# Expert weights in 2 MB parts round a ring of nine slots, with two gather buffers, in a two-layer trunk on one core

## The chip, the cores and the metric

The kernel runs on one core of a Trainium2 chip. The metric is the device time of one execution in microseconds. TensorE (PE) multiplies and writes to PSUM banks; VectorE (DVE) and ScalarE (ACT) take results out of PSUM; GpSimd (POOL) issues indirect transfers (gathers and scatters by row numbers) beside its own arithmetic; SyncE (SP) issues all plain transfers. Each of these engines works through its own list of instructions in order, and they wait for each other on semaphores. All data is float32.

## What is computed

Two sequences of 256 tokens (512 tokens, 1024 wide) go through two layers with shared weights. Layer 0 mixes with a gated DeltaNet and a Hyena convolution, layer 1 with windowed attention. Behind each mixer stands a mixture of experts: one of four groups by a softmax, then two of the group's eight experts.

```python
def hier_moe(h, w_group, w_expert, w_gate, w_up, w_down):
    ...
    for g in range(N_GROUPS):
        hg = silu(einsum('td,edf->tef', t, w_gate[g])) * einsum('td,edf->tef', t, w_up[g])
        out = out + einsum('tef,efd->td', hg * comb[:, g, :, None], w_down[g])

for layer in range(2):
    x = x + mixer(rmsnorm(x, norm_mix[layer]))
    x = x + hier_moe(rmsnorm(x, norm_ffn[layer]), ...)
y = rmsnorm(x, norm_final)
```

The weights of a layer's experts are 96 MB (100.7 million bytes): per expert 1024 x 512 for gate and up together, and 256 x 1024 for down.

## The kernel before

Experts are taken in 16 pairs. Each expert has 64 rows, so a pair is a tile of 128 rows: the tokens that chose the first expert in the upper half, those of the second in the lower, unused rows skipped by a bounds check. Which token stands in which row is worked out behind the router: POOL scatters token numbers into a table in HBM (L1753, eight transfers), SP reads it back (L431), PE transposes it and DVE makes of it `gat_i` and `sca_i`, a column of row numbers for each pair.

The loop over the pairs e runs on all engines at once (e + 1 and e - 1 in it mean neighbours):

- **PE**, per step e: gate/up products of pair e (L814, 32 matmuls over eight blocks of the 1024 rows), transposes of the activations of e - 1 (L866), transposes of the gathered tokens of e + 1 (L848), down products of e - 1 (L822, 16 matmuls).
- **ACT and DVE**: each copies half of the transposed tokens (L1168, L1570); ACT does the silu (L1174) and copies transposed activations (L1178), DVE multiplies with the up half (L1574); each copies half of y (L1184, L1580).
- **POOL**: `gather` (L1760) brings the tokens of a pair from `h_dram` into one of four buffers `xg`; `scatter` (L1764) writes y to `yk_dram`. Before each of them POOL copies the pair's column of row numbers into a small tile (L1774 or L1788 for gathers, L1781 for scatters) and waits for that copy.
- **SP** (L417 to L444): weights lie in two buffers `gu` (4 MB, gate and up of a pair) and two `dn` (2 MB). For each pair it waits until the gate/up products two pairs earlier have been done, issues the 4 MB load, waits for the down products, issues the 2 MB load.

On POOL the order of a step is

```python
pool.wait_ge(e_T, e + (B + 1))          # tokens of e transposed: its buffer is free
gather(e + 4, j, gcur[:, j:j + 1])
pool.wait_ge(e_ya, e + (B + 1))         # both halves of y of pair e copied
pool.wait_ge(e_yd, e + (B + 1))
scatter(e, j, scur[:, j:j + 1])
```

so the gather of a pair e + 5 stands behind the scatter of pair e. The loops are written with `Fori` over groups of four pairs; the first and the last four are written out, and the waits inside the loop compare with registers.

Ahead of layer 0's loop SP issues `gu[0]` when the mixer's output is gated (L471), then the stores of h (L420), then `dn[0]`, `gu[1]` and `dn[1]`. Ahead of layer 1's loop `gu[0]` and both `dn` are loaded behind the attention's projection (L479, L481) and `gu[1]` behind the stores of h (L427). The attention's three weight tiles `aw` are loaded at and behind the end of layer 0's loop (L444, L474), and its output weights `wo1` behind them (L476). Behind a loop SP waits for all scatters, loads y back beside X (`YK`, L467), and DVE adds it with the routing weights.

Everything lies in one tile `arena` of 101 units of 2 KB per partition; the names are views of it, and a view may be reused as soon as the last reader of the one before is done.

Of the kernel before, what the change touches and what calls it, by code (L numbers as in the profile page):

```python
# [125 lines left out]
def trunk_program(nc, x_in, gains, pconst, mconst, dconst, params, w_in, w_ab, w_out0, w_qkv, w_out1,  # L126
# [5 lines left out]
    with ctx:  # L132
# [27 lines left out]
        gu = [units(18 + 16 * s, 16).rearrange("p (h k n) -> p h k n", h=2, k=KT) for s in range(2)]  # L160
        dn = [units(50 + 8 * s, 8).rearrange("p (h f n) -> p h f n", h=2, f=FE // P) for s in range(2)]
# [42 lines left out]
        def c4(a, half=0):  # L204
# [23 lines left out]
        wo1 = units(34, 16).rearrange("p (k n) -> p k n", k=KT)  # L228
        wo = [lambda k: wo0[k // 4][:, k % 4, :], lambda k: wo1[:, k, :]]

        aw = [units(a, 8).rearrange("p (k n) -> p k n", k=KT) for a in (18, 26, 50)]
        QT = units(66, 8).rearrange("p (m t) -> p m t", m=8)
        KTT = units(74, 2).rearrange("p (m t) -> p m t", m=2)
        V = units(76, 2).rearrange("p (t n) -> p t n", t=NT)
        SC = [units(78 + s).rearrange("p (h k) -> p h k", h=2) for s in range(4)]
        PT = [units(82 + 2 * s, 2).rearrange("p (j h q) -> p j h q", j=2, h=4) for s in range(2)]
        negd = units(90).rearrange("p (b k) -> p b k", b=2)
        OT = units(91, 8).rearrange("p (m t) -> p m t", m=8)

        HTOK = [units(a, 8).rearrange("p (t d) -> p t d", t=NT) for a in (54, 42, 66, 66, 66)]  # L240
        GAIN = [units(a, 2) for a in (62, 50, 86, 86, 86)]
        JUNK = [units(a, 2) for a in (64, 52, 88, 88, 88)]
        xg = [units(66 + 2 * s, 2) for s in range(4)]
        xgT = [units(78 + 2 * s, 2).rearrange("p (k t) -> p k t", k=KT) for s in range(2)]
        yt = [units(74 + 2 * s, 2) for s in range(2)]
        sil = [units(88)[:, 256 * s:256 * s + 256] for s in range(2)]
        act_h = [units(89)[:, 256 * s:256 * s + 256] for s in range(2)]
        actT = [units(90)[:, 256 * s:256 * s + 256].rearrange("p (j t) -> p j t", j=2) for s in range(2)]
        YK = units(66, 16).rearrange("p (n d) -> p n d", n=8)
# [15 lines left out]
        rt = units(94, 4)  # L265
# [17 lines left out]
        gcur = sb("gcur", [P, 4], u32)  # L283
        scur = sb("scur", [P, 4], u32)
# [30 lines left out]
        e_cg, e_cs = sem("gather_ids_copied"), sem("scatter_ids_copied")  # L315
# [23 lines left out]
        w_gs, w_ds = sems("gate_up_loaded", 2), sems("down_loaded", 2)  # L339
        e_xg = sems("expert_gathered", 4)  # L340
        e_T, e_xa, e_xd = sem("exp_transposed"), sem("exp_xT_a_copied"), sem("exp_xT_d_copied")
        e_GU, e_si, e_ac = sem("exp_gate_up"), sem("exp_silu"), sem("exp_act")
        e_HT, e_aT, e_D, e_ya, e_yd = (sem(n) for n in (
            "exp_act_transposed", "exp_actT_copied", "exp_down", "exp_y_a_copied", "exp_y_d_copied"))
# [44 lines left out]
        def _(sp):  # L389
# [27 lines left out]
            def moe_loads(L):  # L417
# [3 lines left out]

                sp.dma_start(GAIN[2 * L + 2], gains[2 * L + 2, :, :]).then_inc(ld_gain, 16)
                if L == 0:
                    sp.dma_start(dn[0], w_dn[L, 0, :, :]).then_inc(w_ds[0], 16)
                    sp.wait_ge(r_hd, 16 * NT)
                    sp.wait_ge(s_tr, 16)
                sp.dma_start(gu[1], w_gu[L, 1, :, :]).then_inc(w_gs[1], 16)  # L427
                if L == 0:
                    sp.dma_start(dn[1], w_dn[L, 1, :, :]).then_inc(w_ds[1], 16)
# [3 lines left out]
                B = NPAIR * L  # L433
                with sp.Fori(0, NPAIR // 2 - 1) as i:
                    for j in range(2):
                        g_src = w_gu[L, bass.ds(sp.snap(i * 2 + (j + 2)), 1), :, :].rearrange("o p n -> (o p) n")
                        d_src = w_dn[L, bass.ds(sp.snap(i * 2 + (j + 2)), 1), :, :].rearrange("o p n -> (o p) n")
                        sp.wait_ge(e_GU, i * 2 + (j + 1 + B))
                        sp.dma_start(gu[j], g_src).then_inc(w_gs[j], 16)
                        sp.wait_ge(e_D, i * 2 + (j + 1 + B))  # L440
                        sp.dma_start(dn[j], d_src).then_inc(w_ds[j], 16)
                if L == 0:
                    sp.wait_ge(e_GU, NPAIR - 1)
                    sp.dma_start(aw[0], w_qkv[0, :, :, :]).then_inc(ld_wc[0], 16)  # L444
# [4 lines left out]
                with sp.If(more > CAP):  # L449
                    sp.wait_ge(e_D, NPAIR * (L + 1))  # L450
                    sp.dma_start(gu[1], w_gu[L, 0, :, :]).then_inc(o["w"], 16)
                    sp.dma_start(dn[1], w_dn[L, 0, :, :]).then_inc(o["w"], 16)
                    for r in range(1, ROUNDS):
                        lo = 1 if r == 1 else 0
                        with sp.Fori(lo, NPAIR) as e:
                            g_src = w_gu[L, bass.ds(e, 1), :, :].rearrange("o p n -> (o p) n")
                            d_src = w_dn[L, bass.ds(e, 1), :, :].rearrange("o p n -> (o p) n")
# [34 lines left out]
        def _(pe):  # L492
# [333 lines left out]
            def moe(L):  # L826
# [63 lines left out]
                with pe.Fori(1, NPAIR // 4 - 1) as i:  # L890
                    four(i)
# [1012 lines left out]
```

## Time and profile before

| what | value |
|---|---|
| median of 3 runs | 1483.5 us (1482.18 to 1484.44) |
| the profiled execution, its own time | 1488.28 us |
| its span, first to last instruction | 1486.0 us |
| PE busy | 1201.8 us (81%) |
| DVE, ACT, POOL busy | 398.4, 286.8, 223.5 us |
| moved by DMA | 273.16 MB, mean 184 GB/s |
| chain that ended last | PE 62%, DMA 21%, DVE 9%, issue 4% |

The profiled execution's own time is the span with what lies around it. The chain is followed back from the last instruction, at each step to what released it; its shares say which engines' work stood one behind the other. A busy share over the whole span mixes stages with different limits, so the rows below are mostly of single stages.

### The profile page before, as it was taken

The numbers are of one execution on the slowest core, as the hardware profiler recorded it, in microseconds if no ns is written. First come the engines' busy times: TensorE is split into PE (matmuls) and PEld (weight loads), VectorE is DVE, ScalarE is ACT, GpSimd is POOL, SyncE is SP. The second block draws the span as 40 slices with busy tenths as digits, with TensorE's granted clock in tenths as the row PEclk, the third lists the DMA queues.
The fourth block names the chain that finished last, engine by engine and source line by source line (L and its number), as shares of the span: only waits on it lengthen the run. The fifth ranks groups of instructions, "written<-read, shape, count | busy, mean of one in ns | idle before, by whom it ended". The sixth has DMA issues, their size and how long they took to land.

```text
span 1486.0 us, 16153 instructions
## 1 busy us (share of the span) xinstructions
PE 1201.8 (81%) x6574; PEld 626.4 (42%) x6574; DVE 398.4 (27%) x851; ACT 286.8 (19%) x641; POOL 223.5 (15%) x285
## 2 busy tenths in 40 slices
PE   6999999987998794678877648989899297777771
PEld 3444446566998353223332214464445232322220
DVE  2512211437634212110111022049911210000014
ACT  3111112033130211011111112026621011111112
POOL 0000000536820001111111000013300311111000
PEclk9999998988998896798999878989999598888996
DMA  9111100000002316499999965041001369999974
GB/s 361 57 57 57 58 0 0 0 0 2 4 31 87 131 43 255 146 393 401 408 413 395 392 241 215 1 192 53 1 15 43 141 262 416 402 399 404 388 301 187
DMA packets 27882, 273.16 MB, mean 184 GB/s; under 512 B 7649, under 2 KB 8673, under 8 KB 17761
## 3 DMA queue, kind: packets, MB, share of 16 engines
q1 hardware_dynamic: 18080, 255.33, 42.1%
q0 software_dynamic: 9728, 16.81, 3.1%
q8 instruction: 52, 0.85, 0.2%
q14 instruction: 22, 0.17, 0.0%
HBM read 265.68 MB, written 23.21 MB: 194 GB/s over the span
## 4 chain that ended last, share of the span: by engine, by line
PE 62%; DMA 21%; DVE 9%; issue 4%; POOL 1%; ACT 1%; SPq 1%; DVEq 0%; POOLq 0%; ACTq 0%
DMA arena<-w_gu_dram 18%; PE bank L558 13%; PE bank L814 11%; PE bank L796 8%; PE bank L938 5%; PE bank L822 4%; PE bank L641 4%; PE bank L599 2%; PE bank L606 2%; DVE arena L1645 1%; DVE mx L1648 1%; PE bank L848 1%; PE bank L542 1%; PE bank L501 1%; DMA arena<-yk_dram 1%
## 5 line engine op out<-in xcount | busy, mean ns | idle before, releaser
L814 PE MATMUL bank<-arena 128*64 128x512 f32 x1024 | 269.5, 687 | 108.5 <-DMA arena<-w_gu_dram 104.7
L814 PEld LDWEIGHTS bank<-arena 128*64 128x64 f32 x1024 | 89.0, 157 | 286.3 <-issue 231.2
L558 PE MATMUL bank<-arena 128*128 128x512 f32 x448 | 194.7, 594 | 0.9 <-ACT arena L1036 0.9
L558 PEld LDWEIGHTS bank<-arena 128*128 128x128 f32 x448 | 84.9, 190 | 107.8 <-issue 106.7
L796 PE MATMUL bank<-arena 128*128 128x512 f32 x256 | 114.7, 605 | 7.8 <-DVE arena L1487 7.1
L822 PE MATMUL bank<-arena 128*64 128x512 f32 x512 | 116.9, 599 | 2.2 <-ACT arena L1178 2.2
L1574 DVE TENSOR_TENSOR arena<-arena,bank 128x256 f32<-128x256 f32 x32 | 13.5, 421 | 367.3 <-ACT arena L1174 367.3
L1174 ACT ACTIVATE arena<-bank 128x256 f32<-128x256 f32 x32 | 12.3, 383 | 357.2 <-PE bank L814 357.2
L796 PEld LDWEIGHTS bank<-arena 128*128 128x128 f32 x256 | 48.8, 194 | 66.3 <-issue 56.7
L641 PE MATMUL bank<-arena 64*64 64x64 f32 x1920 | 63.5, 229 | 9.4 <-POOL arena L1710 6.1
L1781 POOL COPY scur<-arena 128x1 uint32 (+1 forms) x32 | 5.8, 182 | 426.6 <-DVE arena L1580 426.6
L938 PE MATMUL bank<-arena 128*128 128x512 f32 x160 | 68.9, 593 | 0.8 <-ACT arena L1036 0.8
L641 PEld LDWEIGHTS bank<-arena 64*64 64x64 f32 x1920 | 61.9, 144 | 11.6 <-POOL arena L1710 7.9
L822 PEld LDWEIGHTS bank<-arena 128*64 128x64 f32 x512 | 34.3, 137 | 62.3 <-issue 59.2
L1824 POOL TENSOR_TENSOR arena<-arena,den 128x512 f32<-128x512 f32 x32 | 33.3, 1039 | 170.7 <-DVE den L1657 169.0
L1335 DVE SCALAR_TENSOR_TENSOR arena<-bank,parm,arena 128x510 f32<-128x510 f32 x24 | 18.0, 748 | 143.4 <-ACT arena L1069 143.4
L1753 POOL DMA_INDIRECT tab_dram<-arena,rowi x16 | 15.6, 973 | 259.7 <-DVE rowi L1558 255.4
L501 PE MATMUL bank<-arena 128*128 128x128 f32 x128 | 20.5, 326 | 39.4 <-DVE arena L1293 35.1
L1697 POOL TENSOR_TENSOR arena<-arena 128x512 f32<-128x512 f32 x8 | 10.2, 1269 | 271.0 <-DVE arena L1371 271.0
L1580 DVE COPY arena<-bank 128x512 f32<-128x512 f32 x32 | 22.1, 692 | 98.1 <-PE bank L822 98.1
L938 PEld LDWEIGHTS bank<-arena 128*128 128x128 f32 x160 | 30.4, 191 | 38.7 <-issue 37.7
L848 PE MATMUL bank<-arena 128*128 128x128 f32 x256 | 35.1, 283 | 11.6 <-DMA arena<-h_dram,gcur 11.6
(230 smaller groups left out, 1443.2 us busy)
## 6 DMA issues: line engine op xcount, KB each, us to landing
arena<-w_gu_dram SPq DMA_DIRECT2D x32, 4096.0 KB, 19.1
arena<-w_dn_dram SPq DMA_DIRECT2D x32, 2048.0 KB, 10.4
arena<-w_in_dram SPq DMA_DIRECT2D x7, 2048.0 KB, 7.9
arena<-yk_dram SPq DMA_DIRECT2D x16, 512.0 KB, 7.5
arena<-w_qkv_dram SPq DMA_DIRECT2D x3, 2048.0 KB, 15.4
arena<-w_out_dram SPq DMA_DIRECT2D x2, 2048.0 KB, 11.0
h_dram<-arena SPq DMA_DIRECT2D x8, 512.0 KB, 2.6
arena<-w_out_dram SPq DMA_DIRECT2D x1, 4096.0 KB, 27.4
```

What stands on the lines that cost most here:

```text
L501: i = tr(pb[4 * (t % 2) + half][:, k * P:(k + 1) * P], HTOK[n][:, t, (4 * half + k) * P:(4 * half + k + 1) * P], ident)
L558: i = mm(pb[m % 4][:, :], wchunk[c % 3][:, k, (m % 4) * P:(m % 4 + 1) * P], HT[:, k, :], start=(k == 0), stop=(k == KT - 1))
L599: q = mm(pb[4 + 2 * (u % 2) + ri][:, :], F[:, i, f * P:(f + 1) * P], UT[:, b, i, :], start=(i == 0), stop=(i == 1))
L606: i = mm(pb[c][:, b * SEQ:(b + 1) * SEQ], YF[:, b, f, c * P:(c + 1) * P], G[:, f, :], start=(f == 0), stop=(f == 3))
L641: i = mm(bank[rows, h * CHUNK:(h + 1) * CHUNK], lhsT[rows, h, :], rhs(rows, h), start=True, stop=True)
L796: i = mm(pb[2 + n % 2][:, :], oT(k)[:, t * P:(t + 1) * P], wo[L](k)[:, c * U:(c + 1) * U], start=(k == 0), stop=(k == KT - 1))
L814: i = mm(out[cols, :], xT[:, k, cols], w[:, h, k, :], start=(k == 0), stop=(k == KT - 1))
L822: i = mm(pb[5 + c][cols, :], aT[:, f, cols], w[:, h, f, c * U:(c + 1) * U], start=(f == 0), stop=(f == 1))
L848: i = tr(pb[half][:, k * P:(k + 1) * P], xg[j][:, (4 * half + k) * P:(4 * half + k + 1) * P], ident)
L938: i = mm(pb[m % 4][:, :], aw[m // 4][:, k, (m % 4) * P:(m % 4 + 1) * P], HT[:, k, :], start=(k == 0), stop=(k == KT - 1))
L1580: v.tensor_copy(yt[j % 2][:, U:2 * U], pb[6][:, :]).then_inc(e_yd, 1)
L1824: g_.tensor_tensor(SC[n % 4], SC[n % 4], bc(den[:, n % 8, :], [P, 2, SEQ], 2), ALU.mult).then_inc(a_p, 1)
```

## The change

The two `gu` and two `dn` buffers become nine slots of 2 MB. A pair's weights come in three parts: A (gate and up, the first four blocks of rows, both experts), B (the other four blocks), C (down). A slot is two runs of four units, which lie side by side in eight of the nine slots; in the ninth they don't, and a part for it is issued as two transfers. Parts are loaded in the order in which PE uses them, A0 B0 A1 B1 C0 A2 B2 C1 and so on, 48 in a layer; part n waits until part n - 9 has been used. PE counts used parts in one semaphore, `w_used`, after each half of the gate/up products and after the down products.

```diff
+        SLOT = [(18, 22), (26, 30), (34, 38), (54, 58), (62, 96), (66, 70), (82, 86), (8, 12), (74, 78)]
+        NSLOT, NPART = len(SLOT), 3 * NPAIR
+        ORDER = [[0, 1, 2, 3, 4, 5, 6, 8, 7], [4, 6, 3, 5, 0, 1, 2, 8, 7]]
...
+            def part_load(L, n):
+                kind, e = PARTS[n]
+                s = ORDER[L][n % NSLOT]
+                if n >= NSLOT:
+                    sp.wait_ge(w_used, NPART * L + n - NSLOT + 1)
+                load_part(L, kind, e, s, w_in_slot[s])
...
+            def part_source(L, kind, e):
+                w = (w_dn if kind == "C" else w_gu)[L, bass.ds(e, 1), :, :].rearrange("o p n -> (o p) n")
+                w = w.rearrange("p (h n) -> p h n", h=2)
+                half = 4 * U * "ABC".index(kind) % (8 * U)
+                return w[:, :, half:half + 4 * U]
...
+            def load_part(L, kind, e, s, landed_sem):
+                src = part_source(L, kind, e)
+                if SLOT[s][1] == SLOT[s][0] + 4:
+                    sp.dma_start(units(SLOT[s][0], 8).rearrange("p (h n) -> p h n", h=2), src).then_inc(landed_sem, 16)
+                else:
+                    for h in range(2):
+                        sp.dma_start(quad[s][h], src[:, h, :]).then_inc(landed_sem, 16)
```

SP's list around the loops (the old `moe_loads` is gone):

```diff
             sp.wait_ge(o_n, HEADS)
             routing_loads(0)
-            sp.dma_start(gu[0], w_gu[0, 0, :, :]).then_inc(w_gs[0], 16)
-            moe_loads(0)
-            for s in (1, 2):
+            for n in range(5):
+                part_load(0, n)
+            store_h(0)
+            sp.wait_ge(p_o, 8)
+            for n in range(5, 8):
+                part_load(0, n)
+            sp.wait_ge(r_lg, 1)
+            part_load(0, 8)
+            read_table(0)
+            for n in range(NSLOT, NPART):
+                part_load(0, n)
+            for s, (kind, e) in enumerate((PARTS[39], PARTS[41], PARTS[45])):
+                sp.wait_ge(w_used, used(0, kind, e))
                 sp.dma_start(aw[s], w_qkv[s, :, :, :]).then_inc(ld_wc[s], 16)
-            sp.wait_ge(e_D, NPAIR)
+            sp.dma_start(GAIN[2], gains[2, :, :]).then_inc(ld_gain, 16)
+            moe_rest(0)
+            sp.wait_ge(s_tr, 24)
             sp.dma_start(wo1, w_out1[:, :, :]).then_inc(ld_wo, 16)
...
+            for n in range(2):
+                part_load(1, n)
             sp.wait_ge(a_pm, 14)
-            sp.dma_start(gu[0], w_gu[1, 0, :, :]).then_inc(w_gs[0], 16)
...
+            for n in range(2, 5):
+                part_load(1, n)
+            sp.wait_ge(a_o, 16)
             routing_loads(1)
```

Layer 1 goes on in the same way (parts 5 to 7 behind its output projection, part 8 behind its router, then the others).

PE waits for each part by itself; the order of its work in a step is as before, written out for all pairs with constant waits (ACT and DVE likewise):

```diff
+                def gate_up(e):
+                    j = e % 2
...
+                    for first, kind in ((0, "A"), (4, "B")):
+                        s = slot_of(L, kind, e)
+                        pe.wait_ge(w_in_slot[s], landed(L, kind, e))
+                        gate_up_products(pb[2 + j], xgT[j], s, first).then_inc(w_used, 1)
...
+                transposes(0)
+                for e in range(NPAIR + 1):
+                    if e < NPAIR:
+                        gate_up(e)
+                    if e:
+                        act_transposes(e - 1)
+                    if e + 1 < NPAIR:
+                        transposes(e + 1)
+                    if e:
+                        down(e - 1)
```

POOL has two buffers `xg` instead of four, and uses the row numbers straight from their table:

```diff
-        xg = [units(66 + 2 * s, 2) for s in range(4)]
+        xg = [units(42 + 2 * s, 2) for s in range(2)]
...
-                            g_.tensor_copy(gcur[:, j:j + 1], gat_i[:, bass.ds(col4, 1)]).then_inc(e_cg, 1)
...
+                def gather(e):
+                    g_.indirect_dma_start(xg[e % 2], None, h_dram[L][:, :],
+                                          bass.IndirectOffsetOnAxis(gat_i[:, e:e + 1], 0),
+                                          bounds_check=last_token, oob_is_err=False).then_inc(e_xg[e % 2], 16)
...
+                for e in range(2):
+                    gather(e)
+                for e in range(NPAIR):
+                    if e + 2 < NPAIR:
+                        pool.wait_ge(e_T, e + B + 1)
+                        gather(e + 2)
+                    pool.wait_ge(e_ya, e + B + 1)
+                    pool.wait_ge(e_yd, e + B + 1)
+                    scatter(e)
```

Views of the arena move to make room for the slots: the attention's weights, Q, K, V, scores and output, the normalised tokens of attention and of the last norm with their gains, the buffers of the expert loop, and the router's tiles. Their shapes and the instructions on them are the same.

## Rows read from the trace of the kernel before

**Rows 1.** The page, part 2: busy share of the DMA engines in 40 slices, tenths.
```profile
DMA  9111100000002316499999965041001369999974
```

**Rows 2.** Windows, layer 0: length; busy of PE, PEld, DVE, ACT, POOL; PEclk; DMA share; GB/s.
```profile
631.70:869.60 237.90, 183.51 (x806) 67.71 (x802) 25.27 (x42) 27.28 (x57) 30.63 (x51) 0.90 0.95 390
...
650.00:855.00 205.00, 158.30 (x698) 59.49 (x698) 21.66 (x36) 23.14 (x48) 25.64 (x42) 0.90 0.98 403
```

**Rows 3.** The chain that ended last, layer 0: start us, us, what.
```profile
605.17 0.14 issue
...
608.12 9.73 PE bank L814 x32
...
628.08 3.61 PE bank L822 x16
...
632.38 18.27 DMA arena<-w_gu_dram
```

**Rows 4.** Groups by line, PE: busy us, mean ns, idle before and releasers.
```profile
L814 PE MATMUL bank<-arena 128*64 128x512 f32 x1024 | 269.5, 687 | 108.5 <-DMA arena<-w_gu_dram 104.7 <-DVE arena L1570 3.8
...
L848 PE MATMUL bank<-arena 128*128 128x128 f32 x256 | 35.1, 283 | 11.6 <-DMA arena<-h_dram,gcur 11.6
```

**Rows 5.** DMA issues of 666 to 669 us: us from issue to landing, last column.
```profile
yk_dram<-arena,scur POOLq DMA_INDIRECT x1, 15.9
arena<-h_dram,gcur POOLq DMA_INDIRECT x1, 16.0
```

**Rows 6.** DMA, empty queue: packets, MB, share (870 to 878); landing (608 to 609).
```profile
q0 software_dynamic: 288, 0.49, 16.4%
...
arena<-h_dram,gcur POOLq DMA_INDIRECT x1, 3.4
```

**Rows 7.** Timeline of an unstarved pair, PE and POOL: start us, us, what.
```profile
631.49 7.04 PE L814 MATMUL bank<-arena 128*64 128x512 f32 x32
...
638.74 1.04 PE L848 MATMUL bank<-arena 128*128 128x128 f32 x8
...
639.70 3.65 PE L822 MATMUL bank<-arena 128*64 128x512 f32 x16
...
644.33 0.18 POOL L1781 COPY scur<-arena 128x1 uint32 x1 [7.67 <-DVE arena L1580]
...
645.30 1.03 POOL L1764 DMA_INDIRECT yk_dram<-arena,scur  x1 [0.79 <-POOL scur L1781]
```

**Rows 8.** The chain at the end of layer 0's loop: start us, us, what.
```profile
865.00 3.68 PE bank L822 x16
...
869.65 3.67 PE bank L822 x16
...
875.11 2.84 DMA yk_dram<-arena,scur
```

**Rows 9.** DMA, 667 to 670 us, 16 KB packets: packets, MB, share of 16 engines.
```profile
q1 hardware_dynamic: 72, 1.18, 96.6%
```

**Rows 10.** DMA, 709 to 712 us, SP's queue (q1) and POOL's (q0).
```profile
q1 hardware_dynamic: 36, 1.18, 91.0%
q0 software_dynamic: 36, 0.00, 0.7%
```

**Rows 11.** DMA issue at 851.05 us, beside 16 KB packets: us to landing.
```profile
yk_dram<-arena,scur POOLq DMA_INDIRECT x1, 10.5
```

**Rows 12.** Timeline of POOL: the last table scatter, 0.30 after the one before.
```profile
594.42 0.96 POOL L1753 DMA_INDIRECT tab_dram<-arena,rowi  x1 [0.30 <-issue]
```

**Rows 13.** Windows of L814 alone, idle 3.80 and 4.67 before: PE, PEld, PEclk, DMA share, GB/s.
```profile
684.20:698.00 13.80, 8.79 (x32) 3.17 (x32) 0.88 1.02 417
751.50:766.20 14.70, 9.72 (x32) 3.13 (x32) 0.82 1.02 434
```

**Rows 14.** The chain, layer 1: the first and the last down.
```profile
1209.50 3.61 PE bank L822 x16
...
1452.73 3.67 PE bank L822 x16
```

More of the change, by code:

```diff
@@ L234, in trunk_program @@
[L234 to L241, printed above, removed]
@@ L888, in moe @@
-                transposes(0, 0)
-                four(0, first=True)
-                with pe.Fori(1, NPAIR // 4 - 1) as i:
-                    four(i)
-                four(NPAIR // 4 - 1, last=True)
-                act_transposes(NPAIR - 1, 3)
-                down(NPAIR - 1, 3)
+                    s = slot_of(L, "C", e)
+                    pe.wait_ge(w_in_slot[s], landed(L, "C", e))
+                    down_products(actT[e % 2], s).then_inc(w_used, 1)
+                transposes(0)
[8 more added lines that the diff above has]
+                        down(e - 1)
@@ L1186, in four @@
-                def four(i, first=False, last=False):
-                    for j in range(4):
-                        e = i * 4 + j
-                        silu(e, j)
-                        if not (first and j == 0):
-                            actT_copy(e - 1, (j - 1) % 4)
-                        if not (last and j == 3):
-                            xT_copy(e + 1, (j + 1) % 4)
-                        if not (first and j == 0):
-                            y_copy(e - 1, (j - 1) % 4)
-                xT_copy(0, 0)
@@ L1582, in four @@
-                def four(i, first=False, last=False):
-                    for j in range(4):
-                        e = i * 4 + j
-                        product(e, j)
-                        if not (last and j == 3):
-                            xT_copy(e + 1, (j + 1) % 4)
-                        if not (first and j == 0):
-                            y_copy(e - 1, (j - 1) % 4)
-                xT_copy(0, 0)
-                four(0, first=True)
-                with dve.Fori(1, NPAIR // 4 - 1) as i:
-                    four(i)
@@ L1598, in moe @@
+                xT_copy(0)
+                for e in range(NPAIR + 1):
+                    if e < NPAIR:
+                        product(e)
+                    if e + 1 < NPAIR:
+                        xT_copy(e + 1)
+                    if e:
+                        y_copy(e - 1)
                 o = ov[L]
```

293 lines of the change are left out of this document (134 added, 159 removed).

## The prediction

> **What bounds the kernel now.** I read the page first [rows 1]. Its 40 slices show two long stretches, one per MoE layer, in which the DMA engines are at nine tenths; elsewhere they are mostly idle. The windows by stage [rows 2] say it in numbers: over 237.9 us of layer 0 the DMA share is 0.95 and PE is busy for 183.5 us. So both expert loops are bound by weight traffic, the rest of the program is not, and the change must be judged inside these loops. The chain [rows 3] runs through the 4 MB gate/up loads (18.27 us for one), then gate/up matmuls (L814), then down (L822).
>
> Three waits matter for what follows. PE waits 104.7 us for gate/up weights, and only 11.6 us for gathered tokens [rows 4]: the gather (L1760) has four buffers today and is never late after the first pair. But it is not quick. A scatter and the gather behind it land 15.9 and 16.0 us after issue when weight loads are in the queue; on an empty queue a gather takes 3.4 us and a scatter 2.84 [rows 5, 6, 8]. The last row to read is the unstarved pair [rows 7]: gate/up, transposes and down pass in 11.9 us (631.49 to 643.35).
>
> **Part 1: the ring.** Before, 12 MB of a layer are in place when its loop begins, and each 4 MB load waits until a whole gate/up is done. After, nine parts (18 MB) are in place and parts are freed by thirds. What remains is 39 parts, 13 pairs. A pair with its share of gather and scatter is 6.29 + 0.5 MB, at 403 GB/s 16.9 us [rows 2], in all 219 us from the first freed part (608.1 + half of the 9.73 us gate/up, at 613 us [rows 3]): 832 us, plus one down (3.65): 836. Today the last down ends at 873.3 [rows 8], in layer 1 at 1456.4 [rows 14]. So if weights still set the end, 37.6 us go from layer 0, and by the same sum 39 from layer 1. That is the offer; whether it is taken depends on part 2.
>
> A and B come as two 8 KB runs per partition instead of one 32 KB run. No row shows 8 KB packets; 16 KB ones take 0.64 us (96.6% of 16 engines for 3 us, over 72 packets) [rows 9], 32 KB ones 1.21 by the same division [rows 10]. I take 0.32, by bytes, which costs no bandwidth; the bounds are that and 0.64, a packet's time not falling at all.
>
> **Part 2: two gather buffers instead of four.** POOL's order is gather(e+2), then wait for y(e), scatter(e), then gather(e+3). So gather(e+3) cannot be issued before down(e) has ended and been copied. PE needs it in transposes(e+3), and these stand ahead of down(e+1) in PE's order. Before, gather(e+5) stood there, with two further pairs to land. Now each down waits for a gather that was released by the down before it: a loop that passes once per pair. Queued behind PE's new wait are down(e+1), its copies and its scatter, and through the scatter the next gather. The cycle, from the end of one down to the next:
> - copies of y: down ends at 643.35, POOL reacts at 644.33 [rows 7]. Today an id copy and its wait come next, 0.97 us before the scatter, and the like before the gather; the change removes them. Scatter starts 0.98 us after down.
> - scatter's start to gather's landing, call it S. On an empty queue: scatter 2.84 [rows 8], and 18 descriptors for both DMAs per engine (288 packets over 16) take 16.4% of 8 us, so 0.66 more for the gather: 3.5 [rows 6]. On a full queue POOL's packets and SP's take turns one by one: 36 against 36 in 3 us of 32 KB packets [rows 10]. So 18 turns of SP come on top. C's load is issued at the end of down and A's 3.6 us later, so SP's queue is never empty in this stretch. Most turns are 8 KB: 2 x 0.64 + 16 x 0.32 = 6.4. Then there is a wait for what SP's queue has already begun: the scatter that ran beside 16 KB packets alone landed in 10.5 us [rows 11], which is 2.84 + 9 x 0.64 + 1.9. S = 3.5 + 6.4 + 1.9 = 11.8. The same sum for a scatter beside today's 32 KB packets, 2.84 + 1.9 + 9 x 1.21 = 15.6, stands against a measured 15.9 [rows 5]. S is bounded by 4.7 (a gather alone, 3.4, issued 1.26 behind the scatter [rows 6, 12]) and by 17.3 (16.0 today, so issued [rows 5, 12]).
> - landing to transposes 0.14 [rows 3], transposes to the end of down 4.61 (638.74 to 643.35) [rows 7].
> - clock: PE now sits idle from about 7.3 us after a down, when gate/up and the activation transposes are done, to about 13. After idles of 3.8 and 4.7 us gate/up took 8.79 and 9.72 us instead of 7.04, at a granted clock of 0.88 and 0.82 over the pair, a mixture of the two levels 2.4 and 1.2 GHz [rows 7, 13]. Here it falls on transposes and down, which are in the loop. I take the least, 1.75 us; bounds 0 and 2.7.
>
> Sum: 0.98 + 11.8 + 0.14 + 4.61 + 1.75 = **19.3 us per pair**. Weights need 16.9, so they are ready and the ring's lead is not used. The loop runs from down(0), which ends at 631.7 as before [rows 3], to down(13), 13 times; the last two pairs wait for no gather: gate/up 7.04, about 0.9 of transposes and copy, down 3.68, and the last down ends 4.64 after that one, 16.25 in all [rows 7, 8]. Layer 0: 631.7 + 13 x 19.3 + 16.25 = 898.9 against 873.3: **+25.6**. Layer 1: 1213.1 + 250.9 + 16.25 = 1480.3 against 1456.4: **+23.9** [rows 14]. Break-even is a cycle of 17.3 us.
>
> The Trainium skill ("DMA: Bandwidth & Descriptors", section on queues, rings and completion order) says that a DMA engine drains a whole packet, typically 9 to 17 descriptors, before it turns to the next ring. By it both of POOL's transfers would pass in one turn each; the rows with equal counts speak against that, and the first rival has the time.
>
> **Part 3: what costs little.** Without the id copies the first gather starts some 0.5 us and the last scatter 0.8 us earlier: -1.3 per layer. SP issues three or four DMAs per pair instead of two, at 0.33 to 0.45 us each, beside PE; without that cover it would be under 1 us a pair. At 500 us five parts go ahead of the first h store; they take 26 us and delay it to about 527, but the first gather of h lands at 605.2 [rows 3]. Parts 5 to 8 go out from 567 to 573 us and have landed by 589; the table scatters that they pass end with POOL's own last issue at 594.4 [rows 12], as now. Attention's weights load at the end of the loop, its gain behind them; all three land before the transposes at 895 to 900, and no wait on them is seen today. The moved tiles change no instruction. Unrolled pairs add straight code with no row to price it; PE's gaps inside a pair are under 1 us today, so between 0 and 1 us; I take 0.
>
> **Sum against the profiled execution** (1488.3 us; its span 1486.0; median of the runs shown 1483.5, 4.8 less): 25.6 + 23.9 - 2.6 = +46.9, so 1535 for that execution and **1530 us** for the median.
>
> **Rivals.**
> 1. *Faster: POOL's descriptors pass in one turn.* Then each transfer waits only once, 1.9 us: S = 3.5 + 2 x 1.9 = 7.3, the cycle is 13.0 without clock loss, and the weights are the bound again: 37.6 + 39 + 2.6 = 79 us less, 1404. It decides once S is below 9.8, or 11.6 if the clock stays up. Against it stand the equal packet counts [rows 10]. This is the skill's rule named above. Chance 0.08.
> 2. *Faster by less: turns as forecast, but no start wait or no slow clock*, a cycle of 15.6 to 17.2 us: 1435 to 1480, mostly above 1455. For it: the 1.9 us rests on one row, and the slow clock may fall on gate/up, outside the loop. Chance 0.15.
> 3. *Much slower: both 8 KB runs of a partition pass in one turn.* S = 3.5 + 1.9 + 18 x 0.64 = 16.9, cycle 24.4, +92 and +90: 1662. For it: every load seen so far has one run per partition, so no row excludes it. Chance 0.11.
> 4. *No gain, no loss*: the cycle lands on 17.3, the loop only replaces the weight wait. Chance 0.05.
>
> My forecast, slower because of the gather loop, has 0.61. Its own range is a cycle of 17.5 to 21 us: 0 to +91 us, 1484 to 1574.
>
> **The numbers.** About 0.2% (3 us) is what a measurement can tell from no change. Faster is rivals 1 and 2, 0.23; the same 0.05; slower 0.72. The range 1455 to 1575 holds the forecast and rivals 2 and 4, 0.81, and leaves out 1 and 3.
>
> **What would show it.** Right: PE's wait for gate/up weights nearly gone, L848 waiting on the gather some 5 us in 13 pairs of each layer (about 130 us in all), gathers landing 10 to 12 us after issue, a DMA share near 0.85 in the loops and a cycle of about 19 us. Wrong: gathers landing in under 8 us, PE still waiting for weights late in the loop, or POOL's packets passing in bunches of nine.

## The result, and the profile after

The changed kernel takes 1576.1 us (median of 4 runs, 1573.92 to 1581.24) against 1483.2 us (1482.18 to 1484.44): ratio 1.063 [1.060, 1.066], **92.8 us slower**. The forecast was 1530 us and a range of 1455 to 1575. The direction and the mechanism were right; the size was half of what came, and the result lies 1 us above the range.

The profiled execution took 1577.6 us, its span 1575.8 us against 1486.0: 89.8 us more. The page's slices of DMA activity, to be laid beside [rows 1]:

```profile
DMA  8111100000022454988878555030005498787834
```

The two stretches of expert loops are still there, but no longer at nine tenths throughout: eights and sevens stand between. The groups by line, PE alone, in the columns of [rows 4] (L870 is the old L814, L905 the old L848; further down L879 is the old L822, L1625 the copy of y, L1803 the scatter):

```profile
L870 PE MATMUL bank<-arena 128*64 128x512 f32 x1024 | 229.8, 602 | 3.3 <-ACT arena L1221 3.3
L905 PE MATMUL bank<-arena 128*128 128x128 f32 x256 | 58.4, 403 | 192.8 <-DMA arena<-h_dram,arena 192.8
```

The wait for gate/up weights is gone, 104.7 us before and none now. The wait for gathered tokens has taken its place and is nearly twice as long, 192.8 us instead of 11.6. L905 itself is slower, 403 ns a matmul for 283. The windows, in the columns of [rows 2]: layer 0's loop from the end of down(0) to that of down(13), and one run of transposes and the down behind it:

```profile
631.50:905.70 274.20, 182.06 (x758) 69.90 (x755) 23.46 (x39) 25.15 (x52) 26.36 (x26) 0.82 0.80 316
...
707.62:709.59 1.97, 1.97 (x10) 1.64 (x12) 0.00 (x0) 0.00 (x0) 0.00 (x0) 0.50 1.00 424
709.59:714.67 5.08, 5.08 (x18) 1.64 (x20) 0.69 (x1) 0.60 (x1) 0.00 (x0) 0.71 0.52 216
```

In the loop the DMA share falls from 0.95 to 0.80 and the rate from 390 to 316 GB/s (first row of [rows 2]), and PE is busy for 182.06 of 274.20 us: neither the weights nor PE set the pace. The second row is the transposes behind a wait: 1.97 us at a granted clock of 0.50, the lower of the two levels, for 1.04 before [rows 7]; during the down behind them the clock rises again (0.71, 5.08 us for 3.65). The chain that ended last, one turn of it (start us, us, what):

```profile
694.28 0.70 DVE arena L1625
...
695.03 0.73 issue
695.76 1.02 POOL yk_dram L1803
...
697.08 10.49 DMA arena<-h_dram,arena
...
707.62 1.97 PE bank L905 x8
709.59 5.08 PE bank L879 x16
```

That is the loop of the forecast, station by station: copy of y, scatter, gather behind it, transposes, down, and the copy again at 714.70. The chain runs through it in both layers; gathers alone are 19% of the whole span's chain. PE's downs in the timeline (start us, us, what) give its length: down(0), down(13) and the last down of layer 0, then the same three of layer 1.

```profile
627.88 3.65 PE L879 MATMUL bank<-arena 128*64 128x512 f32 x16
900.54 5.18 PE L879 MATMUL bank<-arena 128*64 128x512 f32 x16
918.09 3.65 PE L879 MATMUL bank<-arena 128*64 128x512 f32 x16 [0.63 <-ACT arena L1231]
1257.02 3.65 PE L879 MATMUL bank<-arena 128*64 128x512 f32 x16
1525.78 3.65 PE L879 MATMUL bank<-arena 128*64 128x512 f32 x16
1541.80 3.65 PE L879 MATMUL bank<-arena 128*64 128x512 f32 x16 [0.63 <-ACT arena L1231]
```

Thirteen cycles take 905.72 - 631.53 = 274.2 us in layer 0, **21.1 us each**, and 1529.43 - 1260.67 = 268.8 us in layer 1, 20.7 each (forecast 19.3). From down(0) to the last down it is 290.2 us instead of the 241.6 of [rows 3, 8], and 284.8 instead of 243.3 [rows 14]: +48.6 and +41.5, in all 90.1, the whole of the 89.8. What stands ahead of, between and behind the loops has moved by under 1 us.

### The profile page after: what moved, and what is told of

It reads as the page before. It is cut to its first block, busy times and chain, and to the rows that moved or that the text cites. A ratio compares the mean times of both kernels' runs of the same rounds, so it can differ in the third digit from the quotient of the medians.

```text
span 1575.8 us, 15706 instructions
## 1 busy us (share of the span) xinstructions
PE 1217.1 (77%) x6574; PEld 636.7 (40%) x6574; DVE 398.4 (25%) x851; ACT 286.9 (18%) x641; POOL 210.3 (13%) x221
## 4 chain that ended last, share of the span: by engine, by line
PE 59%; DMA 21%; DVE 10%; issue 5%; POOL 3%; ACT 1%; SPq 0%; DVEq 0%; POOLq 0%; ACTq 0%
DMA arena<-h_dram,arena 19%; PE bank L613 12%; PE bank L879 9%; PE bank L851 7%; PE bank L991 4%; PE bank L905 4%; PE bank L696 4%; PE bank L870 3%; PE bank L654 2%; PE bank L661 2%; POOL yk_dram L1803 2%; DVE arena L1683 1%; DVE mx L1686 1%; DVE arena L1625 1%; PE bank L597 1%
## 5 line engine op out<-in xcount | busy, mean ns | idle before, releaser
L870 PE MATMUL bank<-arena 128*64 128x512 f32 x1024 | 229.8, 602 | 3.3 <-ACT arena L1221 3.3
L905 PE MATMUL bank<-arena 128*128 128x128 f32 x256 | 58.4, 403 | 192.8 <-DMA arena<-h_dram,arena 192.8
L879 PE MATMUL bank<-arena 128*64 128x512 f32 x512 | 147.4, 728 | 2.2 <-ACT arena L1231 2.2
L870 PEld LDWEIGHTS bank<-arena 128*64 128x64 f32 x1024 | 74.4, 139 | 151.8 <-issue 147.3
L613 PEld LDWEIGHTS bank<-arena 128*128 128x128 f32 x448 | 84.6, 190 | 108.1 <-issue 107.0
L905 PEld LDWEIGHTS bank<-arena 128*128 128x128 f32 x256 | 46.8, 210 | 200.9 <-DMA arena<-h_dram,arena 187.0
L1803 POOL DMA_INDIRECT yk_dram<-arena x32 | 32.3, 1009 | 558.6 <-DVE arena L1625 558.6
L1615 DVE COPY arena<-bank 128x512 f32<-128x512 f32 x32 | 22.1, 692 | 232.9 <-PE bank L905 232.9
L879 PEld LDWEIGHTS bank<-arena 128*64 128x64 f32 x512 | 41.8, 172 | 89.3 <-issue 86.2
L851 PEld LDWEIGHTS bank<-arena 128*128 128x128 f32 x256 | 48.6, 194 | 66.4 <-issue 56.9
L1221 ACT ACTIVATE arena<-bank 128x512 f32<-128x512 f32 x32 | 19.1, 597 | 279.3 <-PE bank L905 279.3
L1625 DVE COPY arena<-bank 128x512 f32<-128x512 f32 x32 | 22.1, 692 | 127.1 <-PE bank L879 127.1
L556 PE MATMUL bank<-arena 128*128 128x128 f32 x128 | 20.3, 323 | 39.4 <-DVE arena L1338 35.1
L1227 ACT ACTIVATE arena<-bank 128x256 f32<-128x256 f32 x32 | 12.3, 384 | 209.2 <-PE bank L870 209.2
## 6 DMA issues: line engine op xcount, KB each, us to landing
arena<-w_gu_dram SPq DMA_DIRECT2D x58, 2048.0 KB, 12.2
arena<-w_gu_dram SPq DMA_DIRECT2D x12, 1024.0 KB, 11.7
```

The costliest lines, as they stand in the source:

```text
L613: i = mm(pb[m % 4][:, :], wchunk[c % 3][:, k, (m % 4) * P:(m % 4 + 1) * P], HT[:, k, :], start=(k == 0), stop=(k == KT - 1))
L851: i = mm(pb[2 + n % 2][:, :], oT(k)[:, t * P:(t + 1) * P], wo[L](k)[:, c * U:(c + 1) * U], start=(k == 0), stop=(k == KT - 1))
L870: i = mm(out[cols, :], xT[:, k, cols], part_weights(s, h, "A")[:, k - first, :], start=(k == 0), stop=(k == KT - 1))
L879: i = mm(pb[5 + c][cols, :], aT[:, f, cols], part_weights(s, h, "C")[:, f, c * U:(c + 1) * U], start=(f == 0), stop=(f == 1))
L905: i = tr(pb[half][:, k * P:(k + 1) * P], xg[j][:, (4 * half + k) * P:(4 * half + k + 1) * P], ident)
L1625: v.tensor_copy(yt[e % 2][:, U:2 * U], pb[6][:, :]).then_inc(e_yd, 1)
```

## The experiments

The rival theories were: weights still set the end and the loop over gather and scatter only looks like the cause; POOL's packets pass in bunches; the size of SP's packets sets how long a gather takes. The kernel before ran on the same chip each time: 1477.3 us in the first four experiments, 1479.8 in the next four, 1486.9 (one run) in the last two.

**The gather a step ahead.** Two buffers and nine slots as changed; only POOL's order is shifted, so that gather(e + 4) is issued when transposes(e + 2) are done, ahead of scatter(e) and of the wait for y(e).

```diff
+                for e in range(2):
+                    pool.wait_ge(e_T, e + B + 1)
+                    gather(e + 2)
                 for e in range(NPAIR):
-                    if e + 2 < NPAIR:
-                        pool.wait_ge(e_T, e + B + 1)
-                        gather(e + 2)
+                    if e + 4 < NPAIR:
+                        pool.wait_ge(e_T, e + B + 3)
+                        gather(e + 4)
                     pool.wait_ge(e_ya, e + B + 1)
```

> The changed kernel with POOL's order alone changed: gather(e+4) is issued as soon as transposes(e+2) have freed its buffer, ahead of scatter(e), still with two buffers. If the loop through the gather sets the time (my theory), it is gone: PE's wait of 193 us for gathered tokens falls under 30 us, and the weights or PE set the end, by part 1 of the prediction about 79 us under the kernel before: 1400 to 1430 us. If the ring's 8 KB packets have made the weight traffic itself slow (rival: the DMA moves only 316 GB/s in the loop), the time stays near 1576 and PE waits for weights instead. If the pairs written out cost the time, it stays near 1576 as well, with no wait to show for it.

Measured: 1422.0 us (1417.77 to 1422.65), ratio to the kernel before 0.961 [0.957, 0.965]. PE's longest waits (us in total, times, longest us), and the loop of layer 0 in the windows:

```profile
PE bank L870 <- DMA arena<-w_gu_dram: 50.1, 32, 2.9
...
PE bank L879 <- DMA arena<-w_dn_dram: 13.0, 13, 1.9
PE bank L905 <- DMA arena<-h_dram,arena: 11.6, 2, 6.2
```
```profile
631.50:835.40 203.90, 174.87 (x811) 64.08 (x806) 24.58 (x42) 26.86 (x57) 25.30 (x25) 0.97 1.01 422
```

Six lines of POOL's order turn 6% slower into 4% faster. The gather is late only twice, at the start of the loops, as in the kernel before; weights are the bound again, at 422 GB/s, and in small waits of under 3 us. Layer 0's last down ends at 835.4 us. The forecast's part 1 had 836 for the case that weights set the end. From the end of down(0) to that of the last down the layers take 206.4 and 206.6 us, 35.2 and 36.7 less than before, where 37.6 and 39 were offered. The whole kernel is 55 us faster, not the 79 of the first rival's sum: between the layers 7.6 us are lost again (the eighth experiment says to what), the kernels before differ by 6 us between the two chips, and the execution profiled before stood 5 us above its median. The order of gathers and scatters took this gain and 93 us more.

**The gather ahead of its scatter, still behind the copy of y.** The loop stays closed, but scatter(e) is no longer in front of gather(e + 3).

```diff
+                pool.wait_ge(e_T, B + 1)
+                gather(2)
                 for e in range(NPAIR):
-                    if e + 2 < NPAIR:
-                        pool.wait_ge(e_T, e + B + 1)
-                        gather(e + 2)
                     pool.wait_ge(e_ya, e + B + 1)
                     pool.wait_ge(e_yd, e + B + 1)
+                    if e + 3 < NPAIR:
+                        pool.wait_ge(e_T, e + B + 2)
+                        gather(e + 3)
                     scatter(e)
```

> The changed kernel; POOL waits for y(e) as before, but then issues gather(e+3) ahead of scatter(e) instead of behind it. The loop stays; only the scatter's place in it goes. If POOL's and SP's packets take turns one by one, the gather has 9 turns ahead of it instead of 18 and starts 1.32 us earlier: the cycle falls from 21.1 to about 17 us, 1576 - 26 x 4.2 = about 1467. If a transfer of POOL passes in one turn, the gather gains its 1.32 us and the scatter's own 0.7 alone: 19 us, about 1524. If the gather's place is not what counts: 1576.

Measured: 1485.9 us (one run); PE waits 108.6 us for gathers and the cycle is 17.3 and 17.5 us in the two layers. A turn of the chain:

```profile
699.10 0.61 ACT arena L1237
...
700.53 9.71 DMA arena<-h_dram,arena
...
710.29 1.69 PE bank L905 x8
711.98 4.65 PE bank L879 x16
```

The gather without its scatter in front still takes 9.1 and 9.4 us on average in the two layers. So most of the 12.6 us from scatter to landing is one transfer among weight packets, and 3 to 4 us come off with the scatter. It stands nearer to the sum by turns than to that by bunches (1524), 19 us above it, and its cycle is about the break-even of the forecast (17.3).

**The kernel before with two gather buffers.** The old 4 MB and 2 MB loads in 32 and 16 KB runs, with the new order gather(e + 2), scatter(e).

```diff
-        xg = [units(66 + 2 * s, 2) for s in range(4)]
+        xg = [units(66 + 2 * s, 2) for s in range(2)]
...
-                            gather(e + 4, j, gcur[:, j:j + 1])
+                            gather(e + 2, j, gcur[:, j:j + 1])
```

> The kernel before, with only its gather buffers cut from four to two (gather(e+2) where gather(e+4) stood); weights, loops and id copies as they were. If the two buffers alone make the loop, it is slower than the changed kernel, since a turn of SP's queue there is 16 to 32 KB: 18 turns of 0.64 to 1.21 us make 18 to 20 us from scatter to the gather's landing, a cycle of some 27 us, 1483 + 2 x 13 x 10.5 = about 1750 us. If the ring is to blame and not the buffers: 1483.

Measured: 1715.0 us (one run), cycles of 26.3 and 26.2 us where 27 were expected. PE's wait, and the gather in the chain:

```profile
PE bank L848 <- DMA arena<-h_dram,gcur: 325.9, 28, 12.7
```
```profile
710.28 15.03 DMA arena<-h_dram,gcur
725.36 1.97 PE bank L848 x8
727.33 5.17 PE bank L822 x16
```

The loss needs no ring, no parts and no moved tile: the two buffers in this order make it alone, and with larger packets it is larger (scatter's start to landing 17.3 us instead of 12.6).

**Four buffers and eight slots.** The old order with four buffers, one slot of the ring given up for them.

```diff
-        xg = [units(42 + 2 * s, 2) for s in range(2)]
+        xg = [units(a, 2) for a in (42, 44, 74, 76)]
...
-                    if e + 2 < NPAIR:
+                    if e + 4 < NPAIR:
```

> The changed kernel with four gather buffers again; the room is taken from the ninth slot, so the ring has eight (16 MB ahead instead of 18). POOL's order as in the kernel before. My theory: the loop is gone as in the run with the gather ahead, and the missing slot costs at most one part, 5.6 us a layer, if weights set the end: 1400 to 1440 us. Rivals (slow packets, written-out pairs): 1570 to 1590.

Measured: 1428.6 us (1425.85 to 1431.59), ratio 0.966 [0.962, 0.970]; PE waits 48.2 us for gate/up weights, 22.4 for down's and 11.8 for gathers. Buffers cure it as order does. On the same chip it lies 6.6 us above the first experiment, and the four runs of each do not overlap. The two differ in the ninth slot, in the buffers and in when attention's weights are loaded; if the ninth slot is the reason, it brings no more than that once the gather is out of the way.

**Row numbers copied again.** Of the change only this is undone.

```diff
+                    g_.tensor_copy(gcur[:, j:j + 1], gat_i[:, e:e + 1]).then_inc(e_cg, 1)
+                    pool.wait_ge(e_cg, e + B + 1)
...
+                    g_.tensor_copy(scur[:, j:j + 1], sca_i[:, e:e + 1]).then_inc(e_cs, 1)
+                    pool.wait_ge(e_cs, e + B + 1)
```

> The changed kernel with POOL's id copies put back ahead of every gather and scatter, as in the kernel before. The prediction credited the direct use of ids with 0.97 us between the end of a down and its scatter, and with the like before the gather. If that is right, the cycle grows by 1 to 1.9 us, 1576 + 25 to 50 = 1601 to 1626. The trace of the changed kernel says otherwise: a scatter starts 0.73 us after the copy of y has ended although no id copy stands between, so most of the 0.97 is the start of an indirect DMA behind any wait. By that only some 0.45 us per cycle come back (the gather's own 0.67 are hidden while the scatter's packets take their turns): about 1588.

Measured: 1575.2 us (1570.78 to 1575.54), ratio to the kernel before 1.064 [1.057, 1.070]: no difference that can be seen. POOL's timeline (start us, us, what, idle before and its releaser):

```profile
695.83 0.18 POOL L1807 COPY scur<-arena 128x1 uint32<-128x1 uint32 x1 [17.21 <-DVE arena L1626]
696.53 1.03 POOL L1809 DMA_INDIRECT yk_dram<-arena,scur  x1 [0.51 <-POOL scur L1807]
697.56 0.20 POOL L1799 COPY gcur<-arena 128x1 uint32<-128x1 uint32 x1
698.03 1.05 POOL L1801 DMA_INDIRECT arena<-h_dram,gcur  x1 [0.27 <-POOL gcur L1799]
```

With the copies the scatter starts 1.57 us after down has ended, without them 1.53; the gather starts 1.50 after the scatter, without them 1.32. Most of the delay that the prediction took for the copy belongs to the scatter itself: without a copy it is the 0.73 us "issue" in the chain above. In all 0.22 us a cycle, or 5.7 us over 26 cycles by the stations, below what these runs tell apart.

**A and B in 16 KB runs.** A is the first expert's gate/up weights, B the second's, each in 16 KB runs; both are used up only at the end of gate/up.

```diff
-                    for first, kind in ((0, "A"), (4, "B")):
...
+                    both = [slot_of(L, kind, e) for kind in "AB"]
...
+                    i.then_inc(w_used, 2)
```

> The changed kernel with A and B cut otherwise: A is gate and up of a pair's first expert, B of its second, so that a partition's run is 16 KB instead of 8; PE waits for both before its gate/up and marks both used behind it. Same bytes, same slots, two gather buffers. If POOL waits for SP's packets turn by turn, 16 of the 18 turns double: + 16 x 0.30 = 4.8 us per cycle, 1576 + 26 x 4.8 = about 1700. If bytes in the queue and not packets decide: 1576. If small packets are what makes the changed kernel slow: faster than 1576.

Measured: 1512.3 us (one run), a clear miss: faster than with 8 KB runs, not slower. The cycles alternate between 14 and 24.5 us (mean 18.6 and 18.5). Two gathers in the chain:

```profile
700.15 15.07 DMA arena<-h_dram,arena
...
724.53 7.11 DMA arena<-h_dram,arena
```

The edit had changed a second thing that I had not counted: A comes free 3.6 us later. The control is further down.

**A and B in 4 KB runs.** Each part is loaded in two transfers of 1 MB.

```diff
+                if SLOT[s][1] == SLOT[s][0] + 4 and kind != "C":
+                    for c in range(2):
+                        sp.dma_start(units(SLOT[s][0] + 4 * c, 4).rearrange("p (h n) -> p h n", h=2),
+                                     src[:, :, 2 * U * c:2 * U * c + 2 * U]).then_inc(landed_sem, 16)
```

> The changed kernel with runs of 4 KB for A and B in the eight undivided slots (each part in two transfers of 1 MB, whose rows lie in turns). Turn by turn: 14 to 16 of the turns are halved, - 16 x 0.15 = 2.4 us per cycle, 1576 - 26 x 2.3 = about 1515. If bytes decide: 1576. If small packets cost bandwidth that matters: slower than 1576.

Measured: 1536.3 us (one run), cycles 19.8 and 19.0, scatter's start to landing 11.2 and 10.6 us (12.75 and 12.4 with 8 KB). The direction is that of turns by packet size; of the step of some 60 us about two thirds came. SP issues a gate/up part's first half at the same points of the cycle as the whole part in the changed kernel (1.9 and 5.4 us behind the scatter's start) and the second half 0.6 us later, so the time of issue hardly differs; the cost of the two issues was not tried alone.

**The gather ahead, and two of attention's loads later.** The first experiment, with `aw[1]` and `aw[2]` issued behind the loads of `YK`.

```diff
-            for s, (kind, e) in enumerate((PARTS[39], PARTS[41], PARTS[45])):
-                sp.wait_ge(w_used, used(0, kind, e))
-                sp.dma_start(aw[s], w_qkv[s, :, :, :]).then_inc(ld_wc[s], 16)
+            sp.wait_ge(w_used, used(0, *PARTS[39]))
+            sp.dma_start(aw[0], w_qkv[0, :, :, :]).then_inc(ld_wc[0], 16)
...
             moe_rest(0)
+            for s in (1, 2):
+                sp.dma_start(aw[s], w_qkv[s, :, :, :]).then_inc(ld_wc[s], 16)
```

> The run with the gather ahead (1422), with the second and third of attention's weight tiles loaded behind the YK loads, as in the kernel before. In that run the last scatter of layer 0 took 11.45 us to land, beside these loads, where it took 2.84 before: 8 us, which the prediction put at nothing. If that is the price, 1414; if the two loads are then late for attention, 1422 or more.

Measured: **1415.7 us** (1414.96 to 1416.27), ratio 0.957 [0.951, 0.963], the best of all. The last scatter of layer 0 in the chain, in the first experiment and here:

```profile
836.85 11.45 DMA yk_dram<-arena
```
```profile
836.79 3.66 DMA yk_dram<-arena
```

Beside attention's loads the last scatter lands in 11.5 us, without them in 3.7, and everything behind it starts as much earlier (loads of `YK` at 840.5 instead of 848.4); at layer 1's first down 7.1 us of it are left. The whole-time ratios of the two versions, from two chips, overlap; the 7.8 us are shown by the rows.

**No refill.** The changed kernel, its order and buffers untouched, without the loads of parts 9 to 47 and the waits for them.

```diff
-            for n in range(NSLOT, NPART):
-                part_load(0, n)
...
-                        pe.wait_ge(w_in_slot[s], landed(L, kind, e))
+                        if INDEX[kind, e] < NSLOT:
+                            pe.wait_ge(w_in_slot[s], landed(L, kind, e))
```

> The changed kernel, but only the first nine parts of each layer are loaded: parts 9 to 47 are neither loaded nor waited for, and the pairs behind use what lies in the slots, so the output is computed from the wrong weights. POOL's order and its two buffers are as changed. My theory: the order on POOL ties one gather to each down, but what makes the loop long is what the gather meets in the DMA engines. On empty queues scatter start to gather landing should take about 4.7 us (3.4 behind 1.3), the loop 1.5 + 4.7 + 5.6 = 11.8 us, which is also PE's own time for a pair (11.9), so a cycle of about 12 us, layer 0's last down near 631.5 + 15 x 12 = 812 instead of 922, and in all about 110 us less in each layer: 1350 to 1375 us. Rival: the order of waits itself is the cost, whatever the queues hold: 1550 to 1576 us and a cycle of 19 to 21.

Measured: 1349.5 us (one run). The windows of layer 0's loop:

```profile
631.50:792.50 161.00, 156.09 (x756) 58.67 (x754) 23.47 (x39) 25.20 (x52) 26.38 (x26) 0.98 0.21 70
```

Of the 26 cycles 25 take 11.7 to 12.2 us, which is PE's own time for a pair (PE busy for 156 of 161 us, clock 0.98). One takes 19.3: the last of layer 0, in which attention's weights are loaded. The chain there:

```profile
774.65 1.01 POOL yk_dram L1801
...
775.97 8.95 DMA arena<-h_dram,arena
...
784.96 1.97 PE bank L901 x8
786.93 5.52 PE bank L875 x16
```

The same loop of waits costs at most 0.5 us a pair with empty queues, 7.6 us in this one pair with attention's loads beside it, and 9 us in the mean pair of the changed kernel (20.9 us). In the changed kernel layer 1's last cycle, which has no load beside it either, is 11.7 us long too. So the loss is the product of two things: the loop makes the gather's latency count, and the weight packets make that latency long.

**Late release with 8 KB runs**, the control for the 16 KB runs.

```diff
-                        gate_up_products(pb[2 + j], xgT[j], s, first).then_inc(w_used, 1)
+                        last = gate_up_products(pb[2 + j], xgT[j], s, first)
+                        if kind == "B":
+                            last.then_inc(w_used, 2)
```

> The changed kernel with its 8 KB runs, but part A is released together with part B, at the end of gate/up, as in the run with 16 KB runs; the control for that run. Turns by packet size: where SP's queue is full, scatter start to gather landing is 12 to 13 us again, against 16.4 with 16 KB; in the cycles in which the queue runs down before the scatter it is short, as there; so a mean of 8 to 10 us, a cycle of 16.5 to 18 and 1450 to 1500 us, clearly below the 1512 of 16 KB runs. Rival: only the time of release made that run faster, and the packet's size does nothing: 1505 to 1520 us. Second rival: the time of release does nothing, and 16 KB runs were better by themselves: about 1576 us.

Measured: 1510.6 us (one run), as with 16 KB runs. Two turns in the chain:

```profile
692.80 10.64 DMA arena<-h_dram,arena
...
713.22 8.04 DMA arena<-h_dram,arena
```

The first rival had it: the later release made that run faster by itself, some 65 us under the changed kernel, though PE waits for no weights in either. Scatter's start to landing is 9.9 and 10.5 us on average (10.7 with 16 KB), at most 12.3 in layer 0 and 14.1 in layer 1 (16.4 and 16.2 with 16 KB). Packet size does show a little in the loops: from down(0) to the last down the two layers take 505.3 us here, 513.9 with 16 KB and 575.0 in the changed kernel. The whole times hide these 8.6 us, since the run with 16 KB ended its first down 9.8 us earlier. That the shorter turns are those in which SP's queue runs low is borne out by the traces, though no run varies it alone. SP issues the gate/up loads 5.4 and 6.0 us behind the scatter's start here, 1.9 and 5.4 us in the changed kernel. From the scatter's start to the gather's landing 4.50 MB of weights pass in the first of the two turns shown (691.48 to 703.44 us) and 2.62 in the second (711.89 to 721.26), on average 3.3 here and 4.2 in the changed kernel; all turns under 10 us pass 3.1 MB or less, all over 11 us 3.6 or more.

## Why the prediction was right in kind and short in size

**Right:** the ring's offer (37.6 and 39 us, of which 35.2 and 36.7 come once the gather is ahead); the mechanism, shown by the first, third and ninth experiment from three sides; the marks named ahead: the weight wait gone, the wait on the gather in 13 pairs of layer 0 and 12 of layer 1 (181 us for the 130 forecast; the 192.8 above has the first gather of each layer with it), gathers landing 11.3 us after issue on average (10 to 12), a DMA share of 0.80 (0.85). The transfers of the turn shown, in the view of DMA issues (us to landing, as [rows 5]), and then SP's queue (q1) and POOL's (q0) from 700 to 703 us:

```profile
yk_dram<-arena POOLq DMA_INDIRECT x1, 8.2
arena<-h_dram,arena POOLq DMA_INDIRECT x1, 10.5
...
q1 hardware_dynamic: 139, 1.01, 79.6%
q0 software_dynamic: 167, 0.24, 21.6%
```

The counts are near each other, as in [rows 10], but POOL has 167 to SP's 139, and equal counts would also come of bunches of nine on both sides. The order of the packets decides. The trace does not name a packet's engine, but laid end to end by start and length the packets fall into 16 chains; in the 25 cycles with loads beside them 6383 of 7170 POOL packets, 89%, are followed by one of SP's on the same chain: turns one by one. The Trainium skill's rule of 9 to 17 descriptors in a turn ("DMA: Bandwidth & Descriptors", section on queues, rings and completion order), the first rival, is not borne out by this order, nor by the 12.6 us from scatter to landing where that rival had 7.3. An 8 KB packet took 0.31 us (median in the loops), by bytes, and two did not pass in a turn: the third rival's cycle of 24.4 did not come either, though single cycles of 24.0 did.

**Wrong: the cycle, 19.3 us for 20.9 measured.** The step that failed is "S = 3.5 + 6.4 + 1.9", and in it first of all the 3.5. Means over the 26 cycles, with the run without refill (its 25 undisturbed cycles) to split them:

| term, us | forecast | measured | over 26 cycles |
|---|---|---|---|
| end of down to scatter's start | 0.98 | 1.53 | +14 |
| S on empty queues | 3.5 | 5.2 | +44 |
| S, added by weight packets | 8.3 | 7.4 | -23 |
| landing to transposes | 0.14 | 0.08 | -2 |
| transposes and down at full clock | 4.61 | 4.65 | +1 |
| the slow clock | 1.75 | 2.04 | +8 |
| cycle | 19.3 | 20.9 | +42 |

- *S on empty queues.* I took the scatter's landing (2.84) and added only the packets of the gather. But the gather starts 1.32 us behind the scatter and needs its own time to land, in the run without refill 3.3 to 4.6 us; it does not pass in the shadow of the scatter's landing. The prediction had that number, 4.7, and used it only as the lower bound of S, while its own sum for the empty part lay below the bound. In the run without refill, from 668 to 676 us, the packets of both and their landings:

```profile
q0 software_dynamic: 288, 0.47, 19.1%
...
yk_dram<-arena POOLq DMA_INDIRECT x1, 2.7
arena<-h_dram,arena POOLq DMA_INDIRECT x1, 4.2
```

  The Trainium skill ("DMA: Bandwidth & Descriptors", section on the anatomy of one DMA) gives each DMA of this path a fixed part of about 2.0 us, mostly for its completion. The row agrees that there is such a part: the 288 packets of both transfers keep 16 engines busy for 19.1% of 8 us, 1.5 us, yet each takes 2.7 to 4.2 us. It does not agree on where it lies: the scatter starts at 668.09 us, its first packet passes 1.6 us later, and its last ends 0.3 us ahead of the landing.
- *Added by weight packets*: 8.3 was put, 7.4 came. In the 24 cycles in which the scatter starts beside loads it is 7.8: 3.0 until POOL's first packet passes, where I had put 1.9, and 4.7 behind it, where I had put 6.4. The two errors in S half cancel: 12.6 for 11.8.
- *0.98 us to the scatter.* I took POOL's reaction and struck the copy and its wait behind it as saved. With copies restored the delay is 1.57: the 0.55 us belongs to the indirect DMA.
- *The slow clock* falls on transposes and down, as said; 0.3 us more than the least value that I took.

**Wrong: 2.6 us for the row numbers' copies.** Ahead of, between and behind the loops the time changed by 0.3 us in all, and the run with copies is no slower.

Together 46.9 + 42 + 2.6 - 0.5 (the last two pairs of each layer take 16.0 us for the 16.25 put) - 0.3 = 90.7 by these rounded terms, measured 89.8 in the spans. **The range** ended where its own cycle range did, at 21 us; the cycle measured, 20.9, lies inside it, but the end had been worked out with the credit for the copies in it, and the bounds of S (to 17.3) were not kept. That 20.9 lies inside is in part luck: layer 1's last cycle has no load beside it and takes 11.7, which the forecast had not seen; the other 25 take 21.25 on average.

**Attention's weight loads at nothing** does not hold. In the changed kernel they are all that lies beside the last gather of layer 0, and that cycle takes 19.4 us where layer 1's, with no load, takes 11.7. This added nothing to the miss, since the forecast gave every cycle a full load. With the gather ahead, where weights set the end, these loads cost 7.8 us behind layer 0.

## What to carry to other kernels

Before a buffer count is cut, follow each buffer's release through the queue that issues its next transfer: here a gather stood behind a scatter that waits for the step before, and a latency hidden by four buffers entered the cycle; moving one issue a step ahead in the same queue gave 1422 us with the same two buffers. Price such a cycle with each transfer's own landing time under the load beside it, never with its packets alone, and check a sum against the bounds written for it. And once a stage ends earlier, look again at which loads stand beside its last transfer.

## What the hardware showed that I had not expected

- A scatter starts 0.73 us after its last wait when nothing stands in front of it ("issue" in the chain) and 0.51 us after a copy of its row numbers: leaving out the copy, 0.18 us long, with the wait behind it saved 0.04 us.
- Under weight loads POOL's packets begin late, before any turns are taken. Packets by queue, in one cycle of the changed kernel from 695.8 (scatter's start) to 699.3, then 699.8 to 700.3, and in the run without refill from 669.3 to 669.8, 1.2 us after the scatter's start at 668.1:

```profile
q1 hardware_dynamic: 165, 1.22, 93.1%
...
q1 hardware_dynamic: 23, 0.19, 91.5%
q0 software_dynamic: 5, 0.01, 4.3%
```
```profile
q0 software_dynamic: 30, 0.05, 25.9%
```

  On empty queues the first packet passes 1.6 us after the scatter's start in each cycle, beside loads after 4.2 to 4.9 us in 24 cycles of the changed kernel, 4.6 on average: 3.0 us more. With gate/up runs of 4 or 16 KB it is 4.6 on average too, so it is not the length of a packet that SP's queue has begun. What holds the first packet back stays open.
- Freeing a slot 3.6 us later made the kernel some 65 us faster: the loads that it triggers are issued 3.5 us later in the cycle, and 3.3 MB of weights instead of 4.2 pass before the gather has landed. When a transfer is issued can matter more than how soon.
